# The recurrent queries of a hybrid decoder layer computed turned: weights stationary, the 68 own rows moving

## The edit

For the chunks of Qr the two operands change places. `turned_chunk` takes a 128 x 128 block of the weights as the stationary operand (4 heads x 4 tiles of the contraction, for three products: 48 matmuls a chunk) and lets the 68 columns of x move, so that the product comes out turned, a head's 128 features on the partitions and its 68 rows on the columns. The four heads of a group lie side by side in one bank. The root of the mean square now differs by column; VectorE multiplies it in with two operations out of `root_row` and writes `qrT` in place. ScalarE's copy of the product, TensorE's transposes and ScalarE's copy of their result go away, and the recurrence waits for VectorE's write. The diff in full:

```diff
--- before.py
+++ after.py
@@ -158,8 +158,6 @@
 put_after(end_of("K", 0) - 1, ("column_sums",), ("row_sums",))
 for _g in range(NG):
     put_after(end_of("Qa", _g) + 4, ("qT", _g))
-for _g in range(NG):
-    put_after(end_of("Qr", _g) + 1, ("qrT", _g))
 
 SCORES_AT = [later_than("K", 1, 3 + 2 * _h) for _h in range(HEADS)]
 WEIGHTS_AT = [later_than("K", 1, 4 + 2 * _h) for _h in range(HEADS)]
@@ -355,7 +353,6 @@
     lam_in = decay_flat[:, NTRIG:NTRIG + 4 * DK]
 
     *q_x, q_sq = [gate_place[0:M, i * COLS:(i + 1) * COLS] for i in range(NG + 1)]
-    qr_x = o_rnn[:, 0:COLS]
     q_t = [o_rnn[:, i * COLS // 2:(i + 1) * COLS // 2] for i in range(4)]
 
     k_t = [x[:, i * 1024:(i + 1) * 1024] for x in (fb_flat, fa_flat) for i in range(2)]
@@ -535,15 +532,11 @@
                 mm = pe.matmul(bank[0:M, TILES:TILES + 1], xT[:, 0, 0:M], all_ones[:, 0:1], start=True, stop=True)
             elif what == "row_sums":
                 mm = pe.matmul(bank[:, :], all_ones, xT[:, 0, SLOTS:ROWS_T], start=True, stop=True)
-            elif what in ("qT", "qrT"):
-
-                if what == "qT":
-                    pe.wait_ge(flag("q_roped"), n + 1)
-                else:
-                    pe.wait_ge(*emptied("Qr", n))
-                src = q_x[n] if what == "qT" else qr_x
+            elif what == "qT":
+
+                pe.wait_ge(flag("q_roped"), n + 1)
                 for j in range(GH):
-                    mm = turn(bank[:, j * M:(j + 1) * M], src[:, j * P:(j + 1) * P], M)
+                    mm = turn(bank[:, j * M:(j + 1) * M], q_x[n][:, j * P:(j + 1) * P], M)
             elif what == "kT":
                 pe.wait_ge(flag("k_roped"), n // GH + 1)
                 for t in range(TILES):
@@ -666,6 +659,23 @@
                 mm = pe.matmul(bank[0:M, :], hi[:, at + k, :], w_l[:, k, :], start=False, stop=last and k == n - 1)
             mm.then_inc(w_used, 1)
 
+        def turned_chunk(c, bank, first, last, at):
+
+            (w_h, w_l), n = parts(c), row_tiles(c)
+
+            def products(x, w, starts, stops):
+                for j in range(GH):
+                    for k in range(n):
+                        mm = pe.matmul(bank[:, j * M:(j + 1) * M], w[:, k, j * P:(j + 1) * P], x[:, at + k, :],
+                                       start=starts and j == 0 and k == 0, stop=stops and k == n - 1, skip_group_check=True)
+                return mm
+
+            pe.wait_ge(hi_ready, c + 1)
+            products(mine_hi, w_h, first, False)
+            products(mine_lo, w_h, False, False)
+            pe.wait_ge(lo_ready, c + 1)
+            products(mine_hi, w_l, False, last).then_inc(w_used, 1)
+
         def window_chunk(c, kind, banks, kc, free):
 
             (w_h, w_l), last = parts(c), kc == IN_CHUNKS - 1
@@ -703,7 +713,10 @@
                 if KIND[name] == "own":
                     if kc == 0:
                         take(name, g)
-                    rows_chunk(c, banks[0], mine_hi, mine_lo, kc == 0, kc == IN_CHUNKS - 1, kc * CK)
+                    if name == "Qr":
+                        turned_chunk(c, banks[0], kc == 0, kc == IN_CHUNKS - 1, kc * CK)
+                    else:
+                        rows_chunk(c, banks[0], mine_hi, mine_lo, kc == 0, kc == IN_CHUNKS - 1, kc * CK)
                 else:
                     window_chunk(c, KIND[name], banks, kc, [(a_free[b], before) for b, before in banks_of(name, g)] if kc == 0 else None)
             elif c < C_FFN:
@@ -842,7 +855,9 @@
 
             if c < C_OUT and W_IN[c][2] == IN_CHUNKS - 1:
                 name, g, _ = W_IN[c]
-                if KIND[name] == "own":
+                if name == "Qr":
+                    pass
+                elif KIND[name] == "own":
                     whole(act, name, g)
                     bank, free = product_of(name, g)
 
@@ -850,10 +865,6 @@
                     if name == "Qa":
                         act.wait_ge(*read("column_sums"))
                         func(q_x[g], bank[0:M, :], ACT.Copy, scale=root).then_inc(free, 1)
-                    elif name == "Qr":
-                        if g > 0:
-                            act.wait_ge(b_full, task("qrT", g - 1)[1])
-                        func(qr_x, bank[0:M, :], ACT.Copy, scale=root).then_inc(free, 1)
                     else:
                         func(g_silu[:, g * COLS:(g + 1) * COLS], bank[0:M, :], ACT.Silu, scale=root).then_inc(free, 1)
                 elif name == "F":
@@ -991,10 +1002,9 @@
             elif what == "row_sums":
                 _, free = full(what)
                 func(root_row[:, :], root_row[:, :], ACT.Exp, scale=-0.5).then_inc(free, 1)
-            elif what in ("qT", "qrT"):
+            elif what == "qT":
                 bank, free = full(what, n)
-                out = (qT if what == "qT" else qrT)[:, n * GH:(n + 1) * GH, :].rearrange("p h t -> p (h t)")
-                func(out, bank[:, 0:GH * M], ACT.Copy).then_inc(free, 1)
+                func(qT[:, n * GH:(n + 1) * GH, :].rearrange("p h t -> p (h t)"), bank[:, 0:GH * M], ACT.Copy).then_inc(free, 1)
             elif what in ("kT", "wT", "khT"):
                 out = {"kT": kT[:, n, :], "wT": kT[:, n, 0:TILES * M + PG * SLOTS],
                        "khT": khT[:, n % GH, :, :].rearrange("p t d -> p (t d)")}[what]
@@ -1209,7 +1219,7 @@
             first = K("first_tokens").rearrange("p (a b) -> p a b", a=1).broadcast_to([P, GH, SLOTS])
             dve.tensor_tensor(fb[:, :, TAIL:SEQ], fb[:, :, TAIL:SEQ], first, ALU.mult)
             dve.memset(fb[:, :, 0:MINE], 0.0).then_inc(flag("decayed"), 1)
-            dve.wait_ge(*read("qrT", g))
+            dve.wait_ge(*emptied("Qr", g))
             q = qrT[:, g * GH:(g + 1) * GH, :]
             dve.tensor_tensor(q_dec[:, :, SLOTS:M], q[:, :, SLOTS:M], own_decay[:, :, OB:OB + MINE], ALU.mult)
             for s in range(SLOTS):
@@ -1228,6 +1238,16 @@
                     whole(dve, "F", g, j)
                     bank, free = product_of("F", g, j)
                     dve.tensor_tensor(fa[:, j, :], bank[:, :], root_row[:, :], ALU.mult).then_inc(free, 1)
+            if c < C_OUT and W_IN[c] == ("Qr", W_IN[c][1], IN_CHUNKS - 1):
+                g = W_IN[c][1]
+                if g == 0:
+                    dve.wait_ge(*read("row_sums"))
+                whole(dve, "Qr", g)
+                bank, free = product_of("Qr", g)
+                x, out = bank[:, 0:GH * M].rearrange("p (h t) -> p h t", h=GH), qrT[:, g * GH:(g + 1) * GH, :]
+                root = root_row[:, :].rearrange("p (a t) -> p a t", a=1)
+                dve.tensor_tensor(out[:, :, 0:SLOTS], x[:, :, 0:SLOTS], root[:, :, TAIL:SEQ].broadcast_to([P, GH, SLOTS]), ALU.mult)
+                dve.tensor_tensor(out[:, :, SLOTS:M], x[:, :, SLOTS:M], root[:, :, 0:MINE].broadcast_to([P, GH, MINE]), ALU.mult).then_inc(free, 1)
             if ends_rows(c):
                 n, last = ends_rows(c)
                 if (n, last) == (0, False):
```

## What the kernel has to compute

```python
def rms_norm(x, gain):
    xf = x.astype(jnp.float32)
    y = xf * lax.rsqrt(jnp.mean(xf * xf, axis=-1, keepdims=True) + EPS)
    return (y * gain.astype(jnp.float32)).astype(x.dtype)
...
def layer_forward(x, p, pos, attend, rnn_state0, conv_buf0, lam_init, lb, wts):
    ...
    h = rms_norm(x, norm_mix)
    z = h @ w_in
    q_a, k_a, v_a, q_r, f_r, i_r, g_r = jnp.split(z, splits, axis=-1)
    ...
    log_f = jnp.log(lbf + (1.0 - lbf) * jax.nn.sigmoid(zf))
    k_r = (1.0 - lbf) * jax.nn.sigmoid(-zf)
    o_rnn, rnn_state = hgrn2_recurrence(q_r.reshape(B, L, H_RNN, DK_RNN), k_r,
                                        i_r.reshape(B, L, H_RNN, DV_RNN), log_f, rnn_state0)
    o_rnn = rms_norm(o_rnn.astype(x.dtype), rnn_gain) * jax.nn.silu(g_r.reshape(B, L, H_RNN, DV_RNN))
    x = x + jnp.concatenate([o_att.reshape(B, L, D_ATT), o_rnn.reshape(B, L, D_RNN)], axis=-1) @ w_out
    ffn, conv_buf = conv_ffn(rms_norm(x, norm_ffn), conv_buf0, w_gate, w_up, conv_w, conv_b, w_down)
    x = x + ffn
    x = x + jax.nn.sigmoid(rms_norm(x, norm_ple) @ w_ple_gate) * (p @ w_ple_proj)
```

## The kernel as it stood

| | |
|---|---|
| measured, median of 3 | 1059.34 us |
| profiled execution, its own time | 1059.7 us |
| its span on the slowest core (core 5) | 1057.9 us |
| spans of the 8 cores | 1050.9 to 1057.9 us |
| mean granted TensorE clock, slowest core | 0.988 |
| PE busy | 994.9 us (94%) |
| weight loads (PEld) busy | 666.3 us (63%) |
| VectorE (DVE) busy | 683.8 us (65%) |
| ScalarE (ACT) busy | 608.7 us (58%) |
| GpSimd (POOL) busy | 175.6 us (17%) |
| HBM traffic | 234 GB/s over the span |

### Its profile

How to read it: one execution, slowest core, us unless ns; L and a number is a source line. 1 busy time by engine, 2 the same in 40 slices (tenths; PEclk the granted TensorE clock), 3 DMA queues, 4 the chain that set the end, 5 groups by cost and what they waited for, 6 DMA issues and landing times.

```text
span 1057.9 us, 11109 instructions; the slowest of 8 cores (1050.9 to 1057.9 us)
## 1 busy us (share of the span) xinstructions
PE 994.9 (94%) x4494; PEld 666.3 (63%) x4494; DVE 683.8 (65%) x607; ACT 608.7 (58%) x556; POOL 175.6 (17%) x142
## 2 busy tenths in 40 slices
PE   3998997999999999999999999999999999999997
PEld 2876775677776776777765555555555555656554
DVE  3837454459325584345156978777777777888876
ACT  3663573274422565216167777777777776767674
POOL 1000312000010000100020044444444442000000
PEclk9999998999999999999999999999999999999999
DMA  8634453334433333226899999999999999999990
GB/s 246 220 119 154 166 192 124 120 120 148 151 101 128 120 120 128 91 66 206 296 300 264 334 344 342 329 342 340 334 340 342 324 344 339 340 339 344 334 347 32
DMA packets 37091, 247.87 MB, mean 234 GB/s; under 512 B 5168, under 2 KB 5508, under 8 KB 8300
## 3 DMA queue, kind: packets, MB, share of 16 engines
q1 hardware_dynamic: 33408, 238.50, 66.8%
q0 software_dynamic: 3632, 8.65, 3.0%
HBM read 244.37 MB, written 2.81 MB: 234 GB/s over the span
## 4 chain that ended last, share of the span: by engine, by line
PE 57%; ACT 16%; POOL 11%; issue 9%; DVE 5%; DMA 1%; ACTq 0%; SPq 0%; POOLq 0%; DVEq 0%
PE product L676 24%; ACT w_hi L792 11%; PE product L677 8%; PE product L666 6%; PE product L662 6%; PE product L663 6%; POOL tap L1513 3%; POOL conv L1514 3%; POOL tap L1511 3%; DVE w_lo L1078 2%; POOL tap L1510 2%; PE scratch L561 2%; PE scratch L520 1%; DMA w_raw<-in_w_in 1%; ACT conv L792 1%
## 5 line engine op out<-in xcount | busy, mean ns | idle before, releaser
L1078 DVE TENSOR_TENSOR w_lo<-w_raw,w_hi 128x2048 fp32r<-128x2048 f32 (+1 forms) x99 | 226.7, 2298 | 186.0 <-ACT w_hi L792 185.2
L792 ACT ACTIVATE w_hi<-w_raw 128x2048 fp32r<-128x2048 f32 (+1 forms) x99 | 187.2, 1895 | 151.1 <-PE product L676 81.1
L1078 DVE TENSOR_TENSOR w_lo<-w_raw_window,w_hi 128x2048 fp32r<-128x2048 f32 x92 | 214.3, 2341 | 53.1 <-ACT w_hi L792 52.2
L792 ACT ACTIVATE w_hi<-w_raw_window 128x2048 fp32r<-128x2048 f32 x92 | 174.1, 1901 | 31.1 <-PE product L666 31.0
L676 PE MATMUL product<-w_hi,hT_hi 128*128 128x512 f32 x384 | 155.7, 406 | 20.8 <-ACT w_hi L792 20.8
L662 PE MATMUL product<-w_hi,h2T_hi 128*68 128x512 f32 x352 | 139.8, 397 | 14.7 <-ACT w_hi L792 14.7
L676 PE MATMUL product<-w_hi,hT_lo 128*128 128x512 f32 x384 | 153.6, 400 | 0.0
L663 PE MATMUL product<-w_hi,h2T_lo 128*68 128x512 f32 x352 | 138.6, 394 | 0.0
L676 PEld LDWEIGHTS product<-w_hi,hT_hi 128*128 128x128 f32 x384 | 73.7, 192 | 43.7 <-ACT w_hi L792 21.3
L666 PE MATMUL product<-w_lo,h2T_hi 128*68 128x512 f32 x352 | 96.6, 396 | 3.1 <-DVE w_lo L1078 3.0
L676 PE MATMUL product<-w_lo,hT_hi 128*128 128x512 f32 x384 | 93.2, 395 | 0.0
(11 more groups left out here) (236 smaller groups left out, 1364.1 us busy)
## 6 DMA issues: line engine op xcount, KB each, us to landing
w_raw<-in_w_in SPq DMA_DIRECT2D x54, 1024.0 KB, 4.9
w_raw_window<-in_w_gate SPq DMA_DIRECT2D x24, 1024.0 KB, 10.8
w_raw_window<-in_w_up SPq DMA_DIRECT2D x24, 1024.0 KB, 12.6
w_raw_window<-in_w_down SPq DMA_DIRECT2D x24, 1024.0 KB, 11.0
w_raw<-in_w_gate SPq DMA_DIRECT2D x12, 1024.0 KB, 10.8
w_raw<-in_w_up SPq DMA_DIRECT2D x12, 1024.0 KB, 12.4
w_raw<-in_w_down SPq DMA_DIRECT2D x12, 1024.0 KB, 10.9
w_raw_window<-in_w_out SPq DMA_DIRECT2D x10, 1024.0 KB, 8.8
```

Source lines behind the costliest of these rows:

```text
L792: return nc.scalar.activation(out, in_, f, **kw)
L1078: dve.tensor_tensor(flat(lo, c), flat(raw(c), c), flat(hi, c).bitcast(F32), ALU.subtract).then_inc(lo_ready, 1)
```

## Forecast, written ahead of the run

The prediction took TensorE to bound the kernel where the change acts. From 1059.3 us it added 21 for the turned chunks and took off 0.5 for transposes and another 0.5, giving 1079.3 us, between 1074 and 1086 us.

## Measured

Slower: a run takes 2.9% more time than it did.

The kernel takes 1090.04 us (median of four runs, 1088.98 to 1091.02) against 1059.07 us for the kernel before in the same comparison: 31 us more, a ratio of 1.029 with a 95% interval of 1.0274 to 1.0306. It is slower, as forecast, but by half as much again as forecast (20 us), and it lies above the stated range. One statement ahead of the prediction is wrong: in the kernel before, the first of the eight chunks of Qr starts at 153.6 us (not at about 211 us) and the last ends at 277 us.

What follows compares the result with a forecast made beforehand.

Steps and rivals of the forecast that it cites:

- What bounds the kernel: From 230 to 400 us TensorE is nearly always busy, so a Qr chunk's cost reaches the end almost one for one.
- The price of the turned chunk by its loads: Eight Qr chunks: 48 matmuls each, paced by weight loads at 0.112 us, 43 us instead of 22, 21 us more.
- The price of the turned chunk by its clock: Qr chunks on TensorE: granted clock quoted as 0.98 from 230 to 300 us, no term for a change of it.
- What goes away: TensorE's transposes for both groups, 0.5 us, and up to 1 us of a later TensorE wait for ScalarE.
- a later wait: TensorE's later wait for ScalarE, from which the removed ScalarE copies may take up to 1 us.
- VectorE in ScalarE's place: VectorE's two operations a group lie in its idle time; its write comes long before the recurrence reads it.
- The strongest way to the other side: Qr blocks load at about 0.06 us, 2.9 us a chunk; kernel 1060 us or just under; within 0.2% chance 0.04.

## Review

### Why the prediction was right in direction and too small

- **What bounds the kernel: right.** TensorE sets the end in this stretch, and what it loses there is lost at the end. The first state product of the recurrence starts 31.5 us later (344.20 against 312.73 us), and the kernel takes 31 us longer.
- **The price of the turned chunk by its loads: right, with some luck.** Before, a chunk of recurrent queries was 12 matmuls of 512 moving columns, 2.75 us. After, it is 48 matmuls of 68 columns, each with a 128 x 128 stationary block of its own, forecast at 0.112 us each and measured at 0.112 us at full clock: 5.28 us a chunk, 42.2 us for eight against 22.0 us, 20.2 us more. With 128 columns moved instead of 68 the pace stayed at 0.112 us, so the columns don't set it. The luck: the price came from the state product, whose operands are plain fp32; the kernel has 16 such matmuls there and the trace shows 32 records. That a record with fp32r operands would take as long was not argued. The Trainium skill, "TensorE: Matmul & The Clock Gate", section "LDWEIGHTS (loading the stationary operand)", states that a load takes its columns divided by 1.2, in nanoseconds; from that 128 columns are an estimate of 107 ns. The trace comes near it at full clock, with 112 ns from matmul to matmul. At a granted clock of 0.50 the same matmuls took 221 ns each, and there the measurement decides.
- **The price of the turned chunk by its clock: the step that failed.** The prediction quoted granted clocks of 0.98 to 1.00 before and put nothing for a change of them. The clock fell, and this is the main cause of the miss: over the stretch from 150 to 320 us it is 0.83 after against 0.96 before. In or behind each turned chunk it goes to 1.2 GHz, in the first with PE busy without a gap, and the window chunk that follows then runs its 512-column matmuls at 0.43 us instead of 0.23 us until the clock rises again. What it cost is what is left over when the rest is priced: from the first chunk of the queries to the first state product the kernel before takes 159.1 us (153.60 to 312.73) and the kernel after 192.2 us (152.05 to 344.20), 33.0 us more. Less the 20.2 us of the pace, and with the 7.8 us added back that went away (next point but one), some 20 us are left. The windows come near: 0.17 of 170 us is 28.9 us of clock withheld after, 0.04 of it 6.8 us before, 22 us apart.
- **What shows that it is the clock.** Moving 128 columns instead of 68, all else alike, held the clock (0.98 over the stretch) and brought the kernel from 1.029 to 1.0122 of the time before. Leaving the 68 columns and setting half of the matmuls among long ones kept most of the clock (0.95) and brought it to 1.0156. And within one execution of the kernel after the change, a core with 0.05 more clock over 195 us reached the first state product 10.2 us earlier. The Trainium skill, "TensorE: Matmul & The Clock Gate", section "HAM oscillation — how this bites in real kernels", ties the fall of the clock to gaps in which PE idles. Here it fell without one (PE busy 5.40 of 5.40 us as it fell), and the measurement decides. Why short moving operands bring it down stays open.
- **What goes away: too small.** The prediction gave 0.5 us for the transposes and up to 1 us for a later wait. TensorE's wait for ScalarE's `fa` fell from 2.1 to 0.8 us, close to that, and one of 0.4 us for VectorE went away. Unforeseen was that TensorE's wait for GpSimd's queries of the attention, 7.1 us before, fell to 1.5 us: TensorE came to it later by what two turned chunks had cost, so 5.6 us of the loss were hidden. With the 0.5 us of the transposes this is 7.8 us. The prediction read the time from 230 to 400 us, in which TensorE hardly waits; five of the eight chunks, and this wait, lie ahead of it.
- **VectorE in ScalarE's place: right, free.** Its two operations take 0.17 and 0.42 us a group, and `qrT` is written at 225.8 us and read at 279.2 us. With 24 of the 48 matmuls left out, and all the rest of the change in, the kernel took 0.999 of the time before (0.9976 to 1.0004).
- **The strongest way to the other side did not come.** Blocks loaded every 0.06 us, as for the transposes, would have made the change neutral; those of the turned chunks came at 0.112 us.

In sum, from the first chunk of the queries to the first state product: 33 us more = 20 us of short matmuls at 0.112 us + some 20 us of clock - 8 us that went away. In the profile of after the first chunk starts 1.5 us earlier, so the state product comes 31.5 us later.

### What to carry to other kernels

Before swapping operands, count matmuls, not products: with a stationary block of 128 x 128 in fp32r each matmul took 0.112 us here, with 68 and with 128 moving columns. Then ask what the swap does to the clock of its neighbours: here a run of 48 such matmuls brought it down, and the long matmuls behind paid as much again as the run itself cost. If such a run can't be avoided, two things helped here: to break it up among long matmuls (14 us of 31 back), or to let it move columns that nobody reads (18 us back).

### What the runs showed of the hardware

- The granted clock fell to 1.2 GHz while PE was busy without a gap, its weight loads too (5.35 of 5.40 us). 48 matmuls in a row of 68 columns at 0.112 us brought it down in or behind each of the eight chunks on all eight cores; 48 of 128 columns at the same pace did so in or behind none, but for the wait behind the second, where the kernel before has a fall too. Which quantity the chip looks at is left open; the runs only show that moving more columns in the same time kept the clock up, and that setting half of the matmuls among long ones mostly did.
- Even 24 such matmuls (2.7 us) can bring it down where 68-column transposes and score matmuls come behind them: on two cores of eight, to 0.50 from 228 to 232 us, and on the other six not. Before the change the same transposes and scores, behind a chunk of 512-column matmuls, ran at 1.00 on all eight cores.
- The pace of matmuls with 68 columns and a 128 x 128 block follows the clock: 0.112 us at full clock, 0.22 us at a granted clock of 0.50.
